# Attention scores of two heads issued together, from the two halves of the array, into two banks

### Which function is being tuned?

```python
D_MODEL, SEQ, DEPTH = 1024, 256, 2
ATT_GROUPS = ((128, 1), (512, 4), (2048, 16)); HEADS_PER_GROUP = 4; ATT_HEAD_DIM = 64

def dilated_attention(q, k, v, window, dilation, slopes):
    ...
    scores = jnp.einsum('bnqrhd,bnkrhd->bnrhqk', qs, kb) * (Dh ** -0.5)
    alibi = -slopes[:, None, None] * (dilation * dist).astype(jnp.float32)[None]
    scores = jnp.where(valid[None, :, None, None], scores + alibi, NEG_INF)
    m = jnp.max(scores, axis=-1, keepdims=True)
    p = jnp.exp(scores - m)
    den = jnp.sum(p, axis=-1, keepdims=True)
    out = jnp.einsum('bnrhqk,bnkrhd->bnqrhd', p / den, vb)
    lse = (m + jnp.log(den))[..., 0]

def token_mixer(h, w_in, ...):
    proj = h @ w_in                      # 1024 x 7424: q, k, v, retention's q, k, v, and gates
    ...                                  # attention, retention, gates, output product

for layer in range(DEPTH):
    h = rms_norm(x, norm_pre_mix[layer]) * (1.0 + sc1) + sh1
    y = token_mixer(h, w_in[layer], ...)
    x = x + g1 * rms_norm(y, norm_post_mix[layer])
    h = rms_norm(x, norm_pre_ffn[layer]) * (1.0 + sc2) + sh2
    y = swiglu(h, ...) if layer == 0 else moe_swiglu(h, ...)
    x = x + g2 * rms_norm(y, norm_post_ffn[layer])
```

### Which lines change?

Steps now go by pairs. In even steps TensorE issues the scores of heads `i` and `i + 1` alternately: 128 columns of one and of the other, then 256 columns of one and of the other; the even head goes to bank 4 and the odd one to bank 5. VectorE and ScalarE do the softmax of both heads behind it. The probabilities of a head are turned into the bank that held its scores: those of the even head after the next (odd) slab, those of the odd head ahead of the even slab that follows. The products with the values stay where they were, one head in each step.

```diff
--- before.py
+++ after.py
@@ -715,21 +715,26 @@
                         w = min(512, NAT_COLS - at)
                         act.activation(nat[:, 0, at:at + w], src[:, 0:w], ACT.Copy).then_inc(ev_act, 1)
 
+                def probs_turned(j):
+
+                    h = HEADS * l + j
+                    act.wait_ge(pT_psum, h + 1)
+                    if h >= 2:
+                        act.wait_ge(pv_psum, h - 1)
+                    act.activation(probsT[:, j % 2, :], ps(4 + j % 2)[:, 0:3 * P], ACT.Copy).then_inc(pT_ready, 1)
+
                 def attention(i):
 
-                    h = HEADS * l + i
-                    if i < HEADS:
-                        g, hh = divmod(i, HG)
-                        act.wait_ge(sm_ready, h + 1)
-                        for t in range(TILES):
-                            v = probs[:, i % 2, 0:P] if t == 0 else probs[:, i % 2, P:3 * P]
-                            act.activation(v, v, ACT.Exp, bias=neg_max[:, g, hh, t:t + 1],
-                                           accum_out=den[:, g, hh, t:t + 1]).then_inc(p_ready, 1)
-                    if 1 <= i <= HEADS:
-                        act.wait_ge(pT_psum, h)
-                        if h >= 3:
-                            act.wait_ge(pv_psum, h - 2)
-                        act.activation(probsT[:, (i - 1) % 2, :], ps(5)[:, 0:3 * P], ACT.Copy).then_inc(pT_ready, 1)
+                    if i % 2 == 0 and i < HEADS:
+                        for j in (i, i + 1):
+                            g, hh = divmod(j, HG)
+                            act.wait_ge(sm_ready, HEADS * l + j + 1)
+                            for t in range(TILES):
+                                v = probs[:, j % 2, 0:P] if t == 0 else probs[:, j % 2, P:3 * P]
+                                act.activation(v, v, ACT.Exp, bias=neg_max[:, g, hh, t:t + 1],
+                                               accum_out=den[:, g, hh, t:t + 1]).then_inc(p_ready, 1)
+                    if i % 2 and i < HEADS:
+                        probs_turned(i - 1)
 
                 def gates(at):
                     for t in range(TILES):
@@ -741,6 +746,8 @@
                         modulated_high(2)
                         modulated_high(3)
                     ahead(WIN_M[l] + s + 2)
+                    if ATT_FROM < s <= ATT_FROM + HEADS and (s - ATT_FROM) % 2 == 0:
+                        probs_turned(s - ATT_FROM - 1)
                     win_out(s)
                     if ATT_FROM <= s < ATT_FROM + HEADS + 1:
                         attention(s - ATT_FROM)
@@ -1125,26 +1132,26 @@
                     if tiles[-1] == TILES - 1:
                         ins.then_inc(pe_done, 1)
 
+                def turn_probs(j):
+
+                    pe.wait_ge(p_ready, 2 * (HEADS * l + j) + 2)
+                    for b in range(3):
+                        ins = pe.transpose(ps(4 + j % 2)[:, b * P:(b + 1) * P], probs[:, j % 2, b * P:(b + 1) * P], ident)
+                    ins.then_inc(pT_psum, 1)
+
                 def attention(i):
 
-                    if i < HEADS:
-                        h = HEADS * l + i
-                        pr = slice(64 * (i % 2), 64 * (i % 2) + 64)
-                        if h:
-                            pe.wait_ge(sm_ready, h)
-                        o = ps(4)
-                        pe.matmul(o[:, 0:P], qT[pr, i // 2, 0:P], kT[pr, i // 2, 0:P], start=True, stop=True)
-                        pe.matmul(o[:, P:3 * P], qT[pr, i // 2, P:T], kT[pr, i // 2, :], start=True, stop=True)\
-                          .then_inc(sc_psum, 1)
-                    if 1 <= i <= HEADS:
-                        j = i - 1
-                        h = HEADS * l + j
-                        pe.wait_ge(p_ready, 2 * h + 2)
-                        if h:
-                            pe.wait_ge(pT_ready, h)
-                        for b in range(3):
-                            ins = pe.transpose(ps(5)[:, b * P:(b + 1) * P], probs[:, j % 2, b * P:(b + 1) * P], ident)
-                        ins.then_inc(pT_psum, 1)
+                    if i < HEADS and i % 2 == 0:
+
+                        pe.wait_ge(pT_ready, HEADS * l + i)
+                        for c, q, k in ((slice(0, P), slice(0, P), slice(0, P)), (slice(P, 3 * P), slice(P, T), slice(0, T))):
+                            for j in (i, i + 1):
+                                pr = slice(64 * (j % 2), 64 * (j % 2) + 64)
+                                ins = pe.matmul(ps(4 + j % 2)[:, c], qT[pr, j // 2, q], kT[pr, j // 2, k], start=True, stop=True)
+                                if c.start:
+                                    ins.then_inc(sc_psum, 1)
+                    if i % 2 and i < HEADS:
+                        turn_probs(i - 1)
                     if i >= 2:
                         j = i - 2
                         h = HEADS * l + j
@@ -1191,6 +1198,8 @@
                     turn_tile(tr + TR_H, 1, xn_mix[:, 1, :])
                     win(2, [0])
                 for s in range(WIN_SLABS):
+                    if ATT_FROM < s <= ATT_FROM + HEADS and (s - ATT_FROM) % 2 == 0:
+                        turn_probs(s - ATT_FROM - 1)
                     win(s, [1] if l and s < SEAM else range(TILES))
                     if l == 0 and s == 1:
                         for i in range(2):
@@ -1202,8 +1211,8 @@
                     if s == ATT_FROM:
                         pe.wait_ge(ev_act, WIN_GROUPS * l + 5)
                         pe.wait_ge(ev_dve, WIN_GROUPS * l + 5)
-                    if s == ATT_FROM + 2 and l == 0:
-                        pe.wait_ge(mod_done, 8)
+                    if s == ATT_FROM + 2:
+                        pe.wait_ge(mod_done, 24 if l else 8)
                     if ATT_FROM <= s < ATT_FROM + HEADS + 2:
                         attention(s - ATT_FROM)
                     if TURN_FROM <= s < TURN_FROM + 4:
@@ -1596,18 +1605,18 @@
 
                 def attention(i):
 
-                    h = HEADS * l + i
-                    if i < HEADS:
-                        g, hh = divmod(i, HG)
+                    for n in (i, i + 1) if i % 2 == 0 and i < HEADS else ():
+                        h = HEADS * l + n
+                        g, hh = divmod(n, HG)
                         dve.wait_ge(sc_psum, h + 1)
                         if h >= 2:
                             dve.wait_ge(pT_psum, h - 1)
-                        if i < 2 and l:
+                        if n < 2 and l:
                             dve.wait_ge(ro_psum, RH // 2 * l)
-                        o = ps(4)
-                        pr = probs[:, i % 2, :]
-                        dve.scalar_tensor_tensor(pr[:, 0:P], dist[:, g, P:2 * P], -SLOPES[i], o[:, 0:P], ALU.mult, ALU.add)
-                        link(dve.scalar_tensor_tensor(pr[:, P:3 * P], dist[:, g, :], -SLOPES[i], o[:, P:3 * P],
+                        o = ps(4 + n % 2)
+                        pr = probs[:, n % 2, :]
+                        dve.scalar_tensor_tensor(pr[:, 0:P], dist[:, g, P:2 * P], -SLOPES[n], o[:, 0:P], ALU.mult, ALU.add)
+                        link(dve.scalar_tensor_tensor(pr[:, P:3 * P], dist[:, g, :], -SLOPES[n], o[:, P:3 * P],
                                                       ALU.mult, ALU.add))
                         link(dve.tensor_reduce(neg_max[:, g, hh, 0:1], pr[:, 0:P], AX, ALU.max, negate=True))
                         dve.tensor_reduce(neg_max[:, g, hh, 1:2], pr[:, P:3 * P], AX, ALU.max, negate=True)\
```

### What does the profiler show before the change?

The page is one execution under the profiler, slowest core; times in us unless marked ns, Lnnn a source line. Parts: engine busy times, 40 slices in busy tenths (PEclk is TensorE's granted clock), DMA queues, the critical chain, the costliest instruction groups (busy, mean ns, idle before and its releaser), DMA issues.

```text
span 1705.9 us, 20802 instructions
## 1 busy us (share of the span) xinstructions
PE 1627.3 (95%) x7964; PEld 1352.7 (79%) x7965; DVE 1287.9 (75%) x1200; ACT 943.5 (55%) x924; POOL 95.1 (6%) x105
## 2 busy tenths in 40 slices
PE   3899999899999999999999999999999999999996
PEld 3877887688878878878887888888888888878885
DVE  7998586888668655866887988888898888855544
ACT  2343555433343445544776767777676777743443
POOL 1006020000000050200000000000000000000000
PEclk9999999999999999997999999999999999999999
DMA  8996434887328643346997989989898989955510
GB/s 330 359 344 221 150 122 175 359 327 298 147 99 321 260 148 125 123 164 260 352 374 280 363 329 368 345 340 377 319 369 320 368 343 345 375 209 179 197 50 26
DMA packets 64750, 450.47 MB, mean 264 GB/s; under 512 B 9106, under 2 KB 9106, under 8 KB 10516
## 3 DMA queue, kind: packets, MB, share of 16 engines
q1 hardware_dynamic: 63956, 449.27, 69.2%
q0 software_dynamic: 704, 0.05, 0.0%
HBM read 448.24 MB, written 1.05 MB: 263 GB/s over the span
## 4 chain that ended last, share of the span: by engine, by line
PE 89%; DVE 6%; ACT 2%; issue 1%; DMA 1%; SPq 0%; POOL 0%; DVEq 0%; ACTq 0%; POOLq 0%
PE ps L857 25%; PE ps L859 25%; PE ps L858 25%; DVE w_lo L1374 2%; PE ps L974 2%; PE ps L1111 1%; PE ps L1114 1%; PE ps L1113 1%; ACT w_hi L574 1%; PE ps L1283 1%; PE ps L900 1%; PE ps L1146 1%; DMA X<-in_x_dram 1%; PE ps L1137 1%; DVE nat L1389 1%
## 5 line engine op out<-in xcount | busy, mean ns | idle before, releaser
L1374 DVE TENSOR_TENSOR w_lo<-raw_a,w_hi 128x2048 fp32r<-128x2048 f32 x190 | 436.6, 2302 | 167.7 <-ACT w_hi L574 165.0
L1374 DVE TENSOR_TENSOR w_lo<-raw_b,w_hi 128x2048 fp32r<-128x2048 f32 x185 | 423.2, 2291 | 82.8 <-ACT w_hi L574 79.9
L574 ACT ACTIVATE w_hi<-raw_a 128x2048 fp32r<-128x2048 f32 x190 | 362.5, 1911 | 149.5 <-PE ps L859 75.1
L574 ACT ACTIVATE w_hi<-raw_b 128x2048 fp32r<-128x2048 f32 x185 | 354.1, 1914 | 57.7 <-PE ps L859 57.7
L857 PE MATMUL ps<-w_hi,xt_hi 128*128 128x512 f32 (+1 forms) x864 | 342.4, 396 | 7.4 <-DVE xt_lo L1412 5.8
L859 PE MATMUL ps<-w_hi,xt_lo 128*128 128x512 f32 (+1 forms) x864 | 334.9, 388 | 0.0
L858 PE MATMUL ps<-w_lo,xt_hi 128*128 128x512 f32 (+1 forms) x864 | 334.5, 387 | 0.0
L857 PE MATMUL ps<-w_hi,xg_hi 128*128 128x512 f32 x632 | 254.1, 402 | 3.6 <-DVE xg_lo L1797 2.4
L859 PE MATMUL ps<-w_hi,xg_lo 128*128 128x512 f32 x632 | 247.5, 392 | 1.7 <-issue 1.7
L858 PE MATMUL ps<-w_lo,xg_hi 128*128 128x512 f32 x632 | 246.2, 390 | 0.0
L857 PEld LDWEIGHTS ps<-w_hi,xt_hi 128*128 128x128 f32 x864 | 163.7, 190 | 40.9 <-DVE xt_lo L1412 6.3
(11 more groups left out here) (234 smaller groups left out, 1649.8 us busy)
## 6 DMA issues: line engine op xcount, KB each, us to landing
raw_b<-in_experts_dram SPq DMA_DIRECT2D x168, 1024.0 KB, 4.9
raw_a<-in_stream_dram SPq DMA_DIRECT2D x128, 1024.0 KB, 5.7
raw_a<-in_experts_dram SPq DMA_DIRECT2D x98, 1024.0 KB, 4.8
raw_b<-in_stream_dram SPq DMA_DIRECT2D x29, 1024.0 KB, 5.8
table<-in_mix_table_dram SPq DMA_DIRECT2D x2, 576.0 KB, 5.8
X<-in_x_dram SPq DMA_DIRECT2D x1, 1024.0 KB, 10.6
G<-in_post_mix_dram SPq DMA_DIRECT2D x2, 512.0 KB, 5.8
G<-in_post_ffn_dram SPq DMA_DIRECT2D x2, 512.0 KB, 7.2
```

Source lines behind the costliest of these rows:

```text
L574: act.activation(w_hi[:, at % SPLIT_SLOTS, :], raw(j), ACT.Copy).then_inc(hi_done, 1)
L1374: dve.tensor_tensor(w_lo[:, a, :], raw(j), w_hi[:, a, :].bitcast(F32), ALU.subtract).then_inc(lo_done, 1)
```

### How fast was the old version?

| | before |
|---|---|
| time, median of 3 | 1710.62 us (1709.67 to 1712.92) |
| time of the profiled execution | 1707.65 us |
| span of the profiled execution | 1705.9 us |
| TensorE matmul, busy | 1627.3 us (95%) |
| VectorE, busy | 1287.9 us (75%) |
| ScalarE, busy | 943.5 us (55%) |
| mean granted clock of TensorE | 0.987 |
| share of TensorE in the chain that ended last | 89% |

### What happened to the run time?

Change in run time: -0.74%.

| | before | after |
|---|---|---|
| time, median (first comparison) | 1709.67 us (1708.36 to 1712.92, 5 runs) | 1695.27 us (1689.04 to 1698.27, 5 runs) |
| ratio of the times, 95% interval | | 0.9926, 0.9905 to 0.9946 |
| time of the profiled execution | 1707.65 us | 1695.74 us |
| span of the profiled execution | 1705.9 us | 1694.0 us |
| TensorE matmul, busy | 1627.3 us | 1617.1 us |

The kernel is faster by 0.74% (0.54 to 0.95%). The two profiled executions differ by 11.9 us of span.

The account below looks back on a forecast made before the run. TensorE was taken to bound the attention stages; 0.94 us a pair over 12 pairs made 11.3 us, less 1.3 us for layer 0, giving 1700.6 us, range 1696.5 to 1705.5.

Parts of the forecast that it names:

- What bounds the kernel: Attention stage, both layers: TensorE is busy nearly throughout, so its savings reach the end if VectorE keeps up.
- The price of a pair of scores: Attention scores: two heads go from 1.70 to about 0.86 us, as in retention, taking off 0.84 us a pair.
- The return from half to whole array: Transposes behind 64-row scores, 0.48 against 0.33 us: one return fewer saves 0.15 us a pair.
- The extra break in the projections: Turn moved ahead of the even slab adds one more break in the projections, estimated at 0.05 us.
- The deduction for the first layer: Layer 0, VectorE at 95%: softmax of two heads in one burst may delay a slab's low part; 1.3 us off.
- The way to the other side: Interleaved order overlaps poorly, bursts delay low parts or probabilities 1 us a pair; about 1714 us; slower given 0.03.

### Why was the prediction right in its mechanism and a little short in its size?

**What was measured, and its cause.** The time fell from 1709.67 to 1695.27 us (ratio 0.9926, 0.9905 to 0.9946), and from 1705.53 to 1690.16 us in a second comparison with the same matmuls in another order inside the pair (0.9923, 0.9897 to 0.9948). The cause is that the scores of two heads, each on 64 rows of TensorE's array, now stand side by side in its queue. Two heads' scores took 2 x 0.85 us in the chain and now take 0.86 us, and a pair of steps went from 14.96 to 13.98 us. With the value products put between the two heads' scores in ten of the twelve pairs, and all else of the change kept, each of these heads cost 0.85 us again and the kernel took 1705.71 us, the 1705.53 us of before within its interval (0.9972 to 1.0002).

**What bounds the kernel: right.** The prediction read that TensorE sets the pace in both attention stages, so that its savings reach the end. The first layer's attention became 5.85 us shorter (104.42 to 98.57 us) and the second layer's 5.9 us (189.5 to 183.6 us, with the stages around it). The span became 11.9 us shorter. That this meets their sum so closely is chance, as the stretches outside attention changed too, by +0.4, +1.6, -2.6, +3.2 and -2.7 us in order of time, which cancel to -0.1 us.

**The price of a pair of scores: right.** It was taken from retention, where the same shapes for two heads already took 0.64 + 0.22 = 0.86 us; the measured piece is 0.86 us. What it is made of was shown by adding work. Issuing the even head's scores a second time raised the piece to 1.50 us, by 0.64 us; issuing both heads' a second time raised it to 1.51 us. So the passes in one half cost their full time and those in the other half beside them nothing. Of the saved 0.84 us, 0.64 us are two halves at once, and the 0.20 us that are left are one way in from whole-array work to 64 rows fewer.

**The return from half to whole array: right in kind, a little too high.** One return fewer was to save 0.15 us a pair, read off transposes that took 0.48 us behind 64-row matmuls and 0.33 us behind projection matmuls. Afterwards all transposes took 0.33 us, which takes off twice 0.15 us, and the value product that stands behind the scores paid the one return that is left: 0.36 us, where it took 0.17 us behind transposes. Transposes and value products together went from 2.20 to 2.08 us a pair, so 0.12 us were saved. The Trainium skill, "TensorEngine Tiling (Array Packing)", Key Properties, says that changing the tiling mode drains TensorE while different tiles can load weights and multiply in parallel; this trace fits both, with 0.20 us on the way in, 0.15 to 0.19 us on the way out, and 0.86 us for two heads.

**The extra break in the projections: wrong, it costs nothing.** Turning the odd head's probabilities ahead of the even slab was given 0.05 us a pair. These transposes stand directly behind value products, where a projection matmul took 0.28 to 0.29 us in the chain as the first one; the first one behind them took 0.23 us, as any other. The 48 projection matmuls of a pair took 11.06 us before and 11.04 us after. So the pair is made up of 0.84 us for the scores, 0.12 us for the return and 0.02 us here, 0.98 us in all. Forecast were 0.84 + 0.15 - 0.05 = 0.94 us, and the two small misses partly cancel.

**The deduction for the first layer: wrong.** This is the step that failed. 1.3 us were taken off because VectorE was 95% busy there and would do two heads' softmax in one burst, so that a slab's low part (which VectorE makes, after ScalarE has made the high part) might come late. Nothing was lost: the first layer's six pairs gained 5.85 us, where six times 0.98 us is 5.9 us. TensorE's one gap there that is put down to VectorE, 0.3 us, stands behind the layer's first scores both before and after. These are VectorE's operations in the first pair (start us, us, engine, line, what):

```profile
108.39 0.28 DVE L1618 SCALAR_TENSOR_TENSOR probs<-table,ps 128x128 f32<-128x128 f32 x1
...
109.69 2.60 DVE L1398 SCALAR_TENSOR_TENSOR acc<-raw_a,c_act,acc 128x1024 f32<-128x1024 f32 x2
112.71 2.29 DVE L1383 TENSOR_TENSOR w_lo<-raw_a,w_hi 128x2048 fp32r<-128x2048 f32 x1 [0.42 <-ACT w_hi L574]
```

The burst adds no work. It moves the second head's four operations (108.39 to 109.77 us) ahead by one step; two weight accumulations came next, and then VectorE stood idle for 0.42 us until ScalarE, which had done the second head's exponentials first, had the high part. The low part that follows, from 112.71 us, was still in time for TensorE. A high busy share said how much room is left in all, and not that the burst would come late for a consumer.

**The way to the other side did not come.** It held that the interleaved order overlaps poorly and that the bursts hold up work by 1 us in each pair. The order is of no account: with the even head's two matmuls ahead of the odd head's, the pair took 0.86 us and 13.99 us too. And no pair was held up, as all of the 0.98 us arrived. Its 1714 us is not the sum of what it names: 12 us of delays against the 11.3 us saved would be about 1711 us, and the poor overlap had no price.

**The predicted time.** 1700.6 us against 1710.62 us was a gain of 10.0 us; with the terms as measured it would have been 11.8 us, 1698.8 us. The measured median of 1695.27 us lies 1.2 us below the lower end of the range, 1696.5 us; by the ratio, 0.9926 x 1710.62 us = 1698.0 us, it lies inside. The 11.8 us of the pairs lie within both intervals of the ratio (9.2 to 16.2 us, and 8.9 to 17.6 us in the second comparison), so the runs neither show a gain above the pairs nor rule one out.

**Where the other differences come from** is the granted clock, for the most part. From the last retention scores of the second layer to the first gather of the experts' tokens the profile has 89.7 us before and 87.1 us after, and from the first to the last gather 708.0 us and then 711.2 us; the program is the same there. The weight loads of the router's matmuls (duration min/median/max ns, first and last start us), before and after:

```profile
L1061 PEld LDWEIGHTS ps<-router_w,y_sum x32: 190/333/337, 780.3 to 787.4; 128*128 128x128 f32 x32
```

```profile
L1068 PEld LDWEIGHTS ps<-router_w,y_sum x32: 190/192/333, 770.4 to 775.1; 128*128 128x128 f32 x32
```

The median load took 333 ns before and 192 ns after, and from the first load to the last it was 7.1 us before and 4.7 us after, which is nearly all of the 2.6 us. The granted clock of the 20 us there, from 80 us after the last retention scores, was 0.61 before and 0.70 after:

```profile
783.00:803.00 20.00, 17.00 (x85) 16.18 (x84) 9.64 (x30) 7.67 (x12) 1.85 (x2) 0.61 0.29 117
```

```profile
773.20:793.20 20.00, 14.09 (x76) 13.03 (x75) 11.57 (x28) 7.21 (x12) 1.85 (x2) 0.70 0.40 152
```

TensorE waits there for the norms and the routing, and its clock is at the lower of its two levels (1.2 GHz) for a part of the stretch. That part may depend on the change. The stretch up to the first gather took 89.7 us in both kernels that keep the two heads' scores apart (the one before, and the one with the value products between them), and 87.1, 85.6, 87.1 and 86.1 us in the four that have them side by side (the change, one head after the other, the even head's scores twice, both heads' twice). With one profile of each kernel this is a pattern and not shown; if it holds, some 3 us of the gain arise in that stretch and not in attention.

The 3.2 us by which the experts' stretch was longer after the change are mostly the clock as well. In the 20 us from the first gather it was 0.85 before and 0.81 after, and in the 20 us that begin 100 us after it 1.00 and 0.91. That is an estimated 3.0 us of full speed lost before and 5.6 us after, 2.6 us more.

### What carries over to other kernels?

Matmuls that contract over 64 rows are worth placing next to each other in TensorE's queue, one in each half of the array and into a bank each: here two heads' scores then cost what one did, and the border crossings, 0.20 us in and 0.15 to 0.19 us out, were paid once for two. If another stage of the same kernel already does it, its piece of the chain is the price list: retention's 0.86 us gave the price of a pair to the hundredth. A neighbour engine's busy share is no reason to take something off such a gain; look for the wait that its burst would make, and for the slack of the transfer or product behind it.

### What did the runs show of the hardware that was not expected?

The order inside the pair did not matter. With the program's order even 128, even 256, odd 128, odd 256 columns, the records show all the 128-column passes of both halves first, and the pair takes 0.86 us. (The records give the order in which the passes ran; that they were queued in the order of the source is taken from the source.) If the odd head could only have started beside the last pass of the even one, 0.21 us long, it would have been 0.20 + 0.64 + 0.64 - 0.21 = 1.27 us. Retention has the same: its program has 256, 128, 256, 128 columns, and its records are these (start us, us, engine, line, what):

```profile
218.00 0.71 PE L1181 MATMUL ps<-qrT,krT 64*128 64x256 f32 x4
...
218.53 0.39 PE L1182 MATMUL ps<-qrT,krT 64*128 64x128 f32 x4
```

The Trainium skill, "TensorE: Matmul & The Clock Gate", The mechanism, says that matmuls start and end strictly in the order of the program. By that the run would have shown the 1.27 us; here the two halves each went through their own list, and the measurement decides. That holds where nothing else stands between: with whole-array value products between the two heads nothing overlapped (0.42 + 0.43 us for each head).

Work in the idle half was free where the busy half had as much of it: four added passes on one half cost 0.64 us, and four more on the other half 0.01 us.
